# Where the two loads of the gate rows stand in the queue of loads of a hybrid attention layer

## The chip, the cores and the metric

The kernel runs on the 8 cores of one Trainium2 chip. The time is device microseconds (us) of the slowest core. Each core has TensorE (PE, with its weight loads, PEld), VectorE (DVE), ScalarE (ACT), GpSimd (POOL), and SyncE (SP), whose queue issues every DMA of this kernel. A core's transfers are carried by 16 DMA engines.

## The reference

One decoder layer with two attention branches side by side, over 2048 tokens and a width of 1024, all in fp32. Cut to what matters here:

```python
h = rms_norm(x, g_norm[l]) * (1.0 + scale) + shift
proj = h @ w_in[l]
qa, ka, va, za, qb, kb, vb, fb, zb, ga, gb = split_cols(proj, IN_SPLITS)
att_a = sliding_window_gqa_sinks(qa, ka, va, sinks[l])      # 8 heads, window 128
y_a = (att_a * jax.nn.silu(za)) @ w_o_swa[l]
cum = jnp.cumsum(log_sigmoid(fb + b_f[l]), axis=1)
att_b = forgetting_attention(qb, kb, vb, cum)               # 8 heads, all earlier keys
y_b = (att_b * jax.nn.silu(zb)) @ w_o_fox[l]
merged = jax.nn.sigmoid(ga) * y_a + jax.nn.sigmoid(gb) * y_b
x = x + gate * (merged @ w_out[l])
return rms_norm(x, g_final)
```

`ga` and `gb` are the two merge gates, 1024 channels each. What a core's own tokens need of them are "the gate rows".

## The kernel before

Each core owns two blocks of 128 query tokens (c and c + 8 of 16). In a first stage it computes the keys and values of all 2048 tokens, redundantly with the others, and stores them to DRAM. In a second stage, whose order `second_stage()` writes out by hand as one list of steps, it computes the projections of its own tokens, the 8 window heads (list index i = 0 to 7), the 8 forgetting heads (i = 8 to 15), the products with `w_o_swa` and `w_o_fox`, the merge, the product with `w_out` and the last norm. Every engine walks the same list and takes from it the steps that are its own.

The two gates are projected by eight-piece tiles beside the window heads (tiles `g0` to `g3`). Since no room is left in SBUF then, each tile is stored to the DRAM tensor `gate_rows` (L743). The step `load_gates` (L734) brings them back into `gates`: two DMAs of 1024 KB each (L739). SP waits there for two things that are long done by the sixth forgetting head and, as the trace has it, by the third: that the last window head has used its probabilities, and that all four gate tiles are stored. The gates are first used in the step `("gates", 0)`, which stands in `window_products(0)` behind the transpose `("turn_p", last, 2)` of the eighth forgetting head: ACT puts them through a sigmoid at L1422.

A forgetting head h needs:

- its keys, `load_k(h)` (L700): `kA` (1024 KB, L704), `kB` (512 KB, L705) and two rows of forget sums (L706). For h of 2 and more SP first waits until PE has finished the scores of head h - 2, since the key buffer is double. PE waits for them before the head's first score product (L1094, products L1103 and L1104);
- its values, `load_v(h)` (L708, DMA L712): 1024 KB. SP first waits until PE has used the values of head h - 2. PE waits for them before the head's first value product (L1140, products L1142 and L1146).

In the loop of L194 over i, the step i issues the keys of head i + 2 - 8, then (behind the second transpose) the values of head i + 1 - 8. `turn_p` is a transpose of probabilities (PE L1121), copied by ACT (L1403) and split by DVE (L1720). The transpose of group 0 of each head follows a short idle time of PE in nearly every head, which makes it a marker for the period of a head. SP takes its DMAs strictly in the order of the list: one that waits holds back all behind it. Behind the last values in the list come the weights of the output products (`load_unit`, L630).

Of the kernel before, what the change touches and what calls it, by code (L numbers as in the profile page):

```python
# [34 lines left out]
NH = 8  # L35
# [83 lines left out]
def second_stage():  # L119
# [68 lines left out]
    def turn(i, g):  # L188
        order.append(("turn_p", i, g))
        waiting.append((i, g))  # L190
        if len(waiting) > 2:
            value()

    for i in range(NH, last):  # L194
        if i + 2 <= last:
            order.append(("load_k", i + 2 - NH))
        turn(i, 0)
        order.extend([("exp", i, 4), ("score", i + 1, 0), ("score", i + 1, 1), ("exp", i, 5)])
        turn(i, 1)
        order.extend([("load_v", i + 1 - NH), ("exp", i + 1, 0), ("score", i + 1, 2), ("score", i + 1, 3)])  # L200
        turn(i, 2)
        order.extend([("exp", i + 1, 1), ("score", i + 1, 4)])
        if i % 2 == 0:
            order.append(("gate_heads", i // 2 - 1))
        if i == NH + 2:
            order.append(("load_gates",))
        turn(i, 3)
        order.extend([("score", i + 1, 5), ("inverse", i)])
        if NH < i <= NH + WD:

            order.append(("split", U_OA + i - NH - 1))
        if i == last - 1:

            order.extend([("fetch", u) for u in LATE_FETCH])
        turn(i, 4)
        order.append(("exp", i + 1, 2))
        turn(i, 5)
        order.append(("exp", i + 1, 3))
# [37 lines left out]

def build(nc, I, out):
    order = second_stage()

    def numbered(*kinds):  # L260
# [1617 lines left out]
```

## Time and profile before

| | before |
|---|---|
| median of 3 runs | 531.39 us (529.59 to 533.39) |
| the profiled execution, its time | 533.99 us |
| its span, slowest core (core 3) | 532.2 us |
| spans of the 8 cores | 523.1 to 532.2 us |
| PE busy | 462.9 us, 87% |
| DVE busy | 361.3 us, 68% |
| ACT busy | 254.5 us, 48% |
| POOL busy | 178.3 us, 34% |
| DMA queue q1 | 100.63 MB, 63.4% of 16 engines' span |
| chain that ended last | PE 57%, DVE 16%, DMA 8%, ACT 7%, issue 7% |

The time of an execution is the span of its slowest core and about 1.8 us around it. In the profile's rows "idle before <- X" is the time an engine stood still before a row and what the profile thinks released it; "issue" there means that it knows of nothing. A DMA issue's "us to landing" runs from SP's issue to the arrival of its last byte, and so has the time in the queue in it. For the loads of keys, three DMAs on one semaphore, the profile gives no landing; the first score product of a head tells of it where PE stood still before it. The share of DMA is that of the 16 engines, and the granted clock of TensorE ("PEclk") is 1.00 at 2.4 GHz and 0.50 at 1.2 GHz, with values between for a mix.

### The profile page before, as it was taken

How to read it: one execution, taken by the hardware profiler on the slowest of the kernel's cores; microseconds unless marked ns; L12 is line 12 of the kernel's file. 1: busy time of each engine (PE TensorE's matmuls, PEld its weight loads, DVE VectorE, ACT ScalarE, POOL GpSimd, SP SyncE). 2: the span in 40 equal slices, each digit the busy share in tenths (PEclk: the TensorE clock that was granted, in tenths of full speed). 3: DMA queues.
4: the chain of work that ended last, by engine and by line, in shares of the span. 5: the costliest groups of instructions: out<-in, count | busy, mean ns of one | idle time of the engine just before them, and what ended most of it. 6: DMA issues, size and time to landing. Idle time of an engine off the chain costs nothing.

```text
span 532.2 us, 7605 instructions; the slowest of 8 cores (523.1 to 532.2 us)
## 1 busy us (share of the span) xinstructions
PE 462.9 (87%) x2630; PEld 387.3 (73%) x2630; DVE 361.3 (68%) x677; ACT 254.5 (48%) x481; POOL 178.3 (34%) x190
## 2 busy tenths in 40 slices
PE   2356798999999999999899999999969959998892
PEld 0235797999898988999677777777647747786562
DVE  2898775747687768755686545565748848748984
ACT  3223542515050514321735756655649848884432
POOL 2143431011111120131346645667114413257253
PEclk9997898999999999999979999999979979999997
DMA  8996459484758566544534544987699998423731
GB/s 232 329 306 228 130 149 225 115 265 129 219 142 251 144 217 181 142 126 126 197 120 133 172 143 118 278 272 221 187 249 241 317 242 259 159 80 119 241 115 79
DMA packets 54032, 101.12 MB, mean 190 GB/s; under 512 B 5781, under 2 KB 37973, under 8 KB 50134
## 3 DMA queue, kind: packets, MB, share of 16 engines
q1 hardware_dynamic: 53994, 100.63, 63.4%
q8 instruction: 21, 0.34, 0.3%
q14 instruction: 17, 0.14, 0.1%
HBM read 76.35 MB, written 24.26 MB: 189 GB/s over the span
## 4 chain that ended last, share of the span: by engine, by line
PE 57%; DVE 16%; DMA 8%; ACT 7%; issue 7%; POOL 4%; SPq 1%; DVEq 0%; ACTq 0%; POOLq 0%
PE ps L875 11%; PE ps L877 11%; PE ps L876 11%; PE ps L902 7%; PE ps L903 3%; PE ps L1121 3%; DMA ada_w<-in_ada_t 3%; DMA raw<-in_w_values 2%; DVE acc L1463 2%; PE ps L1142 2%; DMA raw<-in_w_units 2%; DVE ada_w L1511 2%; PE ps L1103 2%; ACT p L1393 2%; DVE raw L1782 1%
## 5 line engine op out<-in xcount | busy, mean ns | idle before, releaser
L577 POOL TENSOR_TENSOR wd_lo<-raw,wd_hi 128x512 fp32r<-128x512 f32 (+1 forms) x44 | 71.2, 1618 | 73.2 <-ACT wd_hi L1212 72.5
L902 PE MATMUL ps<-h_ring,wk_hi 128*128 128x512 f32 x224 | 80.6, 402 | 2.2 <-DVE k_sum L1496 2.2
L806 POOL TENSOR_TENSOR k_lo<-k_sum,k_hi 128x256 fp32r<-128x256 f32 x32 | 23.4, 736 | 149.0 <-ACT k_hi L1247 149.0
L1212 ACT ACTIVATE wd_hi<-raw 128x1024 fp32r<-128x1024 f32 x44 | 46.3, 1057 | 41.9 <-PE ps L877 35.0
L577 DVE TENSOR_TENSOR wd_lo<-raw,wd_hi 128x512 fp32r<-128x512 f32 x42 | 35.3, 842 | 45.5 <-ACT wd_hi L1212 45.4
L875 PE MATMUL ps<-wv_hi,h_ring 128*128 128x264 f32 (+1 forms) x224 | 63.9, 285 | 0.0
L876 PE MATMUL ps<-wv_lo,h_ring 128*128 128x264 f32 (+1 forms) x224 | 63.3, 282 | 0.0
L903 PE MATMUL ps<-h_ring,wk_lo 128*128 128x256 f32 x224 | 63.2, 282 | 0.0
L877 PE MATMUL ps<-wv_hi,h_ring 128*128 128x264 f32 (+1 forms) x224 | 63.2, 282 | 0.0
L875 PE MATMUL ps<-wd_hi,h_own 128*128 128x512 f32 (+1 forms) x144 | 58.7, 408 | 3.3 <-DVE wd_lo L577 3.1
L1247 ACT ACTIVATE k_hi<-k_sum 128x256 fp32r<-128x256 f32 x32 | 13.4, 418 | 97.3 <-DMA k_lo_rows<-k_lo 57.9
L876 PE MATMUL ps<-wd_lo,h_own 128*128 128x512 f32 (+1 forms) x144 | 55.9, 388 | 0.0
L877 PE MATMUL ps<-wd_hi,h_own 128*128 128x512 f32 (+1 forms) x144 | 55.9, 388 | 0.0
L902 PEld LDWEIGHTS ps<-h_ring,wk_hi 128*128 128x128 f32 x224 | 42.7, 191 | 11.9 <-DVE k_sum L1496 2.5
L903 PEld LDWEIGHTS ps<-h_ring,wk_lo 128*128 128x128 f32 x224 | 43.0, 192 | 0.0
L1720 DVE TENSOR_TENSOR h_own<-ps,h_own 128x512 fp32r<-128x512 f32 x48 | 32.8, 687 | 14.9 <-ACT h_own L1403 14.7
L1496 DVE TENSOR_REDUCE k_sum<-ps 128x256 f32<-128x512 f32 x32 | 21.5, 687 | 31.3 <-PE ps L903 30.5
L875 PEld LDWEIGHTS ps<-wv_hi,h_ring 128*128 128x128 f32 x224 | 42.2, 188 | 0.2
L876 PEld LDWEIGHTS ps<-wv_lo,h_ring 128*128 128x128 f32 x224 | 42.2, 188 | 0.0
L877 PEld LDWEIGHTS ps<-wv_hi,h_ring 128*128 128x128 f32 x224 | 42.1, 188 | 0.0
L1711 DVE TENSOR_REDUCE part_max<-ps 128x1 f32<-128x512 f32 x48 | 31.6, 681 | 12.6 <-PE ps L1106 11.1
L1403 ACT ACTIVATE h_own<-ps 128x512 fp32r<-128x512 f32 x48 | 28.6, 597 | 19.2 <-PE ps L1121 19.0
(246 smaller groups left out, 1115.7 us busy)
## 6 DMA issues: line engine op xcount, KB each, us to landing
raw<-in_w_units SPq DMA_DIRECT2D x62, 512.0 KB, 5.1
ada_w<-in_ada_t SPq DMA_DIRECT2D x8, 1025.0 KB, 13.7
xt<-in_x_t SPq DMA_DIRECT2D x8, 1024.0 KB, 8.6
k_hi_twice<-k_hi SPq DMA_DIRECT2D x128, 64.0 KB, 2.4
v_parts<-v_st SPq DMA_DIRECT2D x16, 512.0 KB, 3.7
kA<-k_hi_twice SPq DMA_DIRECT2D x8, 1024.0 KB
v<-v_parts SPq DMA_DIRECT2D x8, 1024.0 KB, 8.6
k_lo_rows<-k_lo SPq DMA_DIRECT2D x32, 128.0 KB, 2.5
```

Of the source, the lines that this page charges most:

```text
L577: engine.tensor_tensor(lo[:, cols], raw_of(u)[:, cols], f32(hi[:, cols]), ALU.subtract).then_inc(done, 1)
L806: gp.tensor_tensor(k_lo[:, idx % 2, :], k_sum[:, idx % 2, :], f32(k_hi[:, idx % 2, :]), ALU.subtract).then_inc(k_lo_ready, 1)
L875: nc.tensor.matmul(o, hi, w_hi, start=begin, stop=False)
L876: nc.tensor.matmul(o, hi, w_lo, start=False, stop=False)
L877: return nc.tensor.matmul(o, lo, w_hi, start=False, stop=end)
L902: nc.tensor.matmul(o, wk_hi[:, k, cols], h[:, k, :], start=(k == 0), stop=False)
L903: return nc.tensor.matmul(o[:, 0:PT_], wk_lo[:, k, cols], h[:, k, 0:PT_], start=False, stop=(k == KT - 1))
L1212: nc.scalar.activation(unit_parts(u)[0], raw_of(u), ACT.Copy).then_inc(unit_hi, 1)
L1403: nc.scalar.activation(pt_of(n)[:, :, 0, :], ps[:, turn_bank[key], :].rearrange("p (s t) -> p s t", s=4), ACT.Copy).then_inc(turn_act, 1)
L1496: nc.vector.tensor_reduce(k_sum[:, idx % 2, :], src, AX.X, ALU.add).then_inc(k_summed, 1)
L1711: last = nc.vector.reduce_max(part_max[:, r, c:c + 1], bank, AX.X)
L1720: nc.vector.tensor_tensor(pt_of(n)[:, :, 1, :], ps[:, turn_bank[key], :].rearrange("p (s t) -> p s t", s=4), f32(pt_of(n)[:, :, 0, :]), AL ...
```

## The change

The step `load_gates` moves from the list's index NH + 2 (i = 10, the third forgetting head) to NH + 5 (i = 13, the sixth):

```diff
--- before
+++ after
@@ -202,7 +202,7 @@
         order.extend([("exp", i + 1, 1), ("score", i + 1, 4)])
         if i % 2 == 0:
             order.append(("gate_heads", i // 2 - 1))
-        if i == NH + 2:
+        if i == NH + 5:
             order.append(("load_gates",))
         turn(i, 3)
         order.extend([("score", i + 1, 5), ("inverse", i)])
```

SP alone has a step of that name; the rows of PE, DVE, ACT and POOL are the same in the same order. On SP's queue the place that they leave is between the values of head 3 (the first `v` row) and the keys of head 5 (the `kA` row behind the gates). Before:

```order
L706 DMA kB<-negc_parts 2x2048
L712 DMA v<-v_parts 128x2048
L739 DMA gates<-gate_rows 128x2048 x2
L704 DMA kA<-k_hi_twice 128x2048
L705 DMA kB<-k_lo_rows 64x2048
```

And in the changed kernel, from the same row on:

```order
L706 DMA kB<-negc_parts 2x2048
L712 DMA v<-v_parts 128x2048
L704 DMA kA<-k_hi_twice 128x2048
L705 DMA kB<-k_lo_rows 64x2048
L706 DMA kB<-negc_parts 2x2048
```

The keys of head 5 now follow the values of head 3 at once, and so does all behind them. The place where the gates arrive is at the end of the heads' loads on the same queue, behind the keys of head 7 and between the values of head 6 and of head 7:

```order
 L705 DMA kB<-k_lo_rows 64x2048
 L706 DMA kB<-negc_parts 2x2048
-L712 DMA v<-v_parts 128x2048 x2
+L712 DMA v<-v_parts 128x2048
+L739 DMA gates<-gate_rows 128x2048 x2
+L712 DMA v<-v_parts 128x2048
 L630 DMA raw<-in_w_units 128x1024 x9
```

The values of head 7 and the nine loads of weights now stand behind the gates, where they stood ahead of nothing but each other. No DMA is added or removed, and none changes its size.

## Rows read from the trace of the kernel before

**Rows 1.** Spans and granted clock of four cores.
```profile
core 0: 528.2 us, clock 0.962
...
core 2: 527.9 us, clock 0.962
core 3: 532.2 us, clock 0.959
...
core 6: 528.9 us, clock 0.968
```

**Rows 2.** Windows, core 3: length; busy PE, PEld, DVE, ACT, POOL; PEclk, DMA share, GB/s.
```profile
402.00:412.00 10.00, 9.49 (x57) 6.93 (x57) 8.72 (x19) 9.36 (x22) 4.18 (x5) 1.00 1.02 260
432.00:442.00 10.00, 9.91 (x48) 7.60 (x46) 7.33 (x16) 5.68 (x12) 3.34 (x5) 0.75 0.97 221
452.00:462.00 10.00, 9.41 (x57) 7.07 (x58) 8.46 (x18) 8.59 (x21) 3.78 (x7) 1.00 0.49 187
```

**Rows 3.** Timeline of PE, core 3: start, length, instruction, idle before and releaser.
```profile
404.87 0.63 PE L1121 MATMUL ps<-ident,p 128*128 128x128 f32 x4 [0.37 <-ACT p L1393]
...
415.02 0.63 PE L1121 MATMUL ps<-ident,p 128*128 128x128 f32 x4 [0.36 <-ACT p L1393]
...
424.81 0.63 PE L1121 MATMUL ps<-ident,p 128*128 128x128 f32 x4 [0.37 <-DVE h_own L1720]
...
431.37 0.76 PE L1103 MATMUL ps<-kA,qA_fox 128*128 128x512 f32 x1 [5.45 <-issue]
...
442.26 0.63 PE L1121 MATMUL ps<-ident,p 128*128 128x128 f32 x4 [0.36 <-DVE h_own L1720]
```

**Rows 4.** Timeline of SP's queue, core 3: start of each issue.
```profile
408.23 0.33 SPq L712 DMA_DIRECT2D v<-v_parts  x1
408.65 0.84 SPq L739 DMA_DIRECT2D gates<-gate_rows  x2
412.87 0.32 SPq L704 DMA_DIRECT2D kA<-k_hi_twice  x1
...
418.37 0.33 SPq L712 DMA_DIRECT2D v<-v_parts  x1
...
445.38 9.96 SPq L712 DMA_DIRECT2D v<-v_parts  x2
```

**Rows 5.** DMA issues near 408, 409, 418, 445, 455 us: count, size, us to landing.
```profile
v<-v_parts SPq DMA_DIRECT2D x1, 1024.0 KB, 8.9
gates<-gate_rows SPq DMA_DIRECT2D x1, 1024.0 KB, 11.0
...
gates<-gate_rows SPq DMA_DIRECT2D x2, 1024.0 KB, 12.5
...
v<-v_parts SPq DMA_DIRECT2D x1, 1024.0 KB, 16.1
...
v<-v_parts SPq DMA_DIRECT2D x1, 1024.0 KB, 7.6
...
v<-v_parts SPq DMA_DIRECT2D x1, 1024.0 KB, 5.9
```

**Rows 6.** Timeline of PE, the same place, cores 6, 2 and 0.
```profile
425.51 0.63 PE L1121 MATMUL ps<-ident,p 128*128 128x128 f32 x4 [0.38 <-DVE h_own L1720]
428.90 0.47 PE L1103 MATMUL ps<-kA,qA_fox 128*128 128x512 f32 x1 [2.29 <-ACT p L1393]
438.82 0.63 PE L1121 MATMUL ps<-ident,p 128*128 128x128 f32 x4 [0.37 <-DVE h_own L1720]
...
427.07 0.76 PE L1103 MATMUL ps<-kA,qA_fox 128*128 128x512 f32 x1 [5.92 <-issue]
...
428.31 0.77 PE L1103 MATMUL ps<-kA,qA_fox 128*128 128x512 f32 x1 [4.59 <-issue]
```

**Rows 7.** Timeline, core 3: first values of head 7, first use of the gates.
```profile
467.70 0.63 PE L1142 MATMUL ps<-h_own,v 128*128 128x512 f32 x2
...
468.24 1.06 ACT L1422 ACTIVATE gates<-gates 128x1024 f32<-128x1024 f32 x1
```

## The prediction, made before the changed kernel was run

> **What bounds the kernel now.** I read the spans of the cores first, then a table of windows over the forgetting heads, then PE's timeline there and the queue of loads beside it. PE is the busiest engine over the whole span, but the question is only what it waits for between the third forgetting head and the eighth.
>
> The windows [rows 2] show a stretch in which two things run at their limit at once. From 402 to 412 us PE is busy 9.49 of 10 us, and the DMA engines are busy for all of it (share 1.02) at 260 GB/s. At 432 they still are (0.97). At 452 they are half idle (0.49). So the loads of the heads form one queue that never empties until shortly after 442 us, and anything put into it early delays everything behind it by its own length; what is put behind its end delays little.
>
> PE's timeline on core 3 [rows 3] shows the bill. The marker transposes stand at 404.87, 415.02 and 424.81: a head takes 10.15 us (with the extra transposes of `gate_heads`, even i) or 9.79 us. The next marker is at 442.26, so that head took 17.45 us. In it PE stood idle for 5.45 us, until 431.37, ahead of the first score product of head 5. The profile names no releaser. PE had everything else, and the only load this product needs is the keys of head 5. The rest of the excess is clock: the granted clock is 0.75 from 432 to 442 us [rows 2], a mix of 2.4 and 1.2 GHz, right after PE had stood idle, and the score product at 431.37 takes 0.76 us.
>
> **The gates are what the keys waited for.** On SP's queue [rows 4] the values of head 3 are issued at 408.23, the two gate loads at 408.65 and 409.1, the keys of head 5 at 412.87, the values of head 4 at 418.37. Landings [rows 5]: the values 8.9 us after issue, at 417.1. The first gate load 11.0 after issue, at 419.7. The two together have a median of 12.5, which for two is their mean, so the second took 14.0 and landed at 423.1. The gates thus held the queue for 423.1 - 417.1 = 6.0 us. The keys were there 8.3 us after them (431.37), and the values of head 4 at 418.37 + 16.1 = 434.5.
>
> **The sum, step by step.**
>
> *Removed from its old place.* Everything behind the gates comes 6.0 us earlier. The keys of head 5 land at 431.4 - 6.0 = 425.4. PE is ready for them at 431.37 - 5.45 = 425.9. So the idle time goes, with 0.5 us to spare, and with it the lowered clock. The head then costs what an even one does, 10.15 us, and not 17.45: core 3 gains 7.3 us.
>
> *The other cores*, since the time is that of the slowest [rows 1]. On core 6 [rows 6] the markers are 438.82 - 425.51 = 13.31 us apart, so it gains 13.31 - 10.15 = 3.2 us (idle 2.29, released by the same load although the row names ACT). Cores 2 and 0 stood idle 5.92 and 4.59 us, and gain at least that. This gives core 3 532.2 - 7.3 = 524.9, core 6 528.9 - 3.2 = 525.7, core 0 at most 528.2 - 4.6 = 523.6, core 2 at most 527.9 - 5.9 = 522.0. The slowest would be core 6 at 525.7, which is 6.5 less than 532.2.
>
> *What is late next.* Behind the old place the queue needs, per head, between these bounds. Above: from the values of head 3 to those of head 4, 434.5 - 417.1 = 17.4, less the gates' 6.0, is 11.4 us. Below: from the values of head 4 to those of head 6 (issued 445.38, 7.6 to landing, so 453.0) 18.5 us for two heads, 9.25 each. PE needs about 10.0 a head (the mean of 9.79 and 10.15). I take 10 us, since between ends on both sides of PE's own need the windows show both at their limit at once, and keep the ends: with 9.25 nothing more is late, with 11.4 the keys of each further head come 1.4 us later against PE. For short waits of this kind I charge 0.3 us.
>
> *Put into its new place.* SP issues the gates as soon as the values of head 6 are issued, which PE's progress sets: 445.38 before, 438.1 after. Those values land, counted from the values of head 4 at 434.5 - 6.0 = 428.5, two heads later: 447.0 to 451.3. The gates take 6.0 more: 453.0 to 457.3. The last values, head 7's, came 3.1 us behind a finished neighbour where the queue was full (434.5 - 431.4), so they land at 456.1 to 460.4. They are wanted at 467.70 - 7.3 = 460.4 [rows 7]: 4.3 to 0.0 us to spare. The gates are wanted at 468.24 - 7.3 = 460.9, with 3.6 to 7.9 us to spare. The cover is the half-empty DMA stretch from 452 us on [rows 2]: the gates' 6.0 us fit into its idle share of 5 us per 10 and what follows. Were that cover gone, the last values would be late by what is missing, at a price of one for one. The cost I take is nothing. SP's own issue time (0.84 us for the two, rows 4) moves with them; at the new place SP next waits for PE anyway.
>
> *The rule for bandwidth, beside the row.* The row says that 3 MB of values and gates and 1.5 MB of keys took from 408.23 to 431.37. The Trainium skill ("HBM Reference", Specifications (TRN2)) puts the share of a core at about 358 GB/s while both cores of a pair stream. By that figure, as an estimate, the 4.7 MB would have taken 13.2 us and landed at 421.4, before PE asked for them: no wait, and a change worth nothing. The trace shows the wait and 221 to 260 GB/s at full DMA share, so the measurement decides.
>
> *The total.* In this execution: 533.99 - 6.5 = 527.5 us. The median of the runs, 531.39, is 2.6 us lower than this execution, and which core is slowest in it isn't shown. A slowest core of another run need not have this core's large idle time: the mean over the four cores of the rows is (7.3 + 3.2 + 5.9 + 4.6) / 4 = 5.3 us. Between 5.3 and 6.5 I take 5.9, less 0.3 for the short waits: 5.6. Predicted: 531.39 - 5.6 = 525.8 us.
>
> **The rivals.**
>
> *The queue stays the bound.* The bytes are the same, and if a head's loads take 11.4 us against PE's 10, the wait returns in three short pieces ahead of the heads 5 to 7: 3 x 1.4 - 0.5 = 3.7 us. For it: DMA shares near 1.0 with the gates and after them. Against: 9.25 us a head in the last two. Core 3 would gain 7.3 - 3.7 = 3.6: 527.8 us. Chance 0.17.
>
> *The keys of head 5 come late for another reason*, and the gates' bytes were carried in gaps: no gain, 531.4. For it: the profile names no releaser of the wait, and gives the keys no landing. Against: 6.0 us of gates lie between two landings of a queue that shows no gaps. Chance 0.05.
>
> *Slower: the last values.* Head 7's values now wait for 2 MB of gates, and the nine weight loads behind them too. PE would stand idle ahead of the first value product of head 7, with the lowered clock after it as at 431.37. The whole gain is used up when they land 7.3 us later than wanted, at 467.7; slower by 1% (5.3 us) from 473.0 on, which is 12.6 us behind my latest estimate. For it: nothing but the new order. The price at that point: 536.7 us. Chance 0.04.
>
> *My forecast*, the wait gone and nothing in its place: 0.74, its own range 524.1 (the full 7.3 of core 3) to 527.0.
>
> **How the numbers follow.** What a measurement of this kernel can tell from no change is about 1%, or 5.3 us, so faster means below 526.1. The forecast's 5.6 is just over that line: of its 0.74 I put 0.53 on the faster side and 0.21 within. The queue-bound case gives 0.02 faster and 0.15 same, the third case 0.05 same, the last 0.04 slower. That is 0.55 faster, 0.41 same, 0.04 slower. The range reaches from 523.6 (7.3 and half a microsecond) to 529.6, which takes in the queue-bound case and half of what lies between it and no change.
>
> **What would show each step.** In the changed kernel's PE timeline the idle time ahead of head 5's first score should be under 0.5 us and all heads from the third on 9.6 to 10.2 us long, with a granted clock of 1.00. The values of head 4 should land about 11 us after issue in place of 16.1. The gates should land 7 or more us ahead of the first sigmoid, and head 7's first value product should follow without idle time. The first long wait of the forgetting heads, ahead of head 2, is untouched. New idle times ahead of the first scores of heads 6 and 7 speak for the queue; one ahead of head 7's first values for the slower case. An idle time of some 5 us ahead of head 5 that is still there would make the prediction wrong.

## The result, and the profile after

| | before | after |
|---|---|---|
| median of 6 runs | 532.92 us (529.59 to 537.82) | 527.93 us (524.77 to 543.05) |
| ratio after / before | | 0.989, 95% interval 0.9843 to 0.9938 |
| profiled execution: time, span of the slowest core | 533.99, 532.2 us (core 3) | 527.15, 525.3 us (core 4) |
| mean span of the 8 cores | 527.1 us | 521.2 us |

The ratios here and below leave a few disturbed executions out, the medians don't. The changed kernel is faster by 1.1%, and the interval excludes no change. In the two profiled executions the mean core gained 5.9 us.

The spans and clocks of the changed kernel, as in [rows 1]:

```profile
core 3: 522.6 us, clock 0.969
core 4: 525.3 us, clock 0.966
...
core 6: 515.3 us, clock 0.974
core 7: 523.6 us, clock 0.970
```

PE's timeline on core 4, the new slowest, with the markers of heads 1 to 5 and the first score products of heads 2 and 5 (start, length, instruction, idle before and releaser):

```profile
389.23 0.63 PE L1121 MATMUL ps<-ident,p 128*128 128x128 f32 x4 [0.60 <-DVE h_own L1720]
...
396.57 0.76 PE L1103 MATMUL ps<-kA,qA_fox 128*128 128x512 f32 x1 [6.24 <-issue]
...
406.87 0.63 PE L1121 MATMUL ps<-ident,p 128*128 128x128 f32 x4 [0.37 <-ACT p L1393]
...
417.01 0.63 PE L1121 MATMUL ps<-ident,p 128*128 128x128 f32 x4 [0.36 <-ACT p L1393]
...
426.82 0.63 PE L1121 MATMUL ps<-ident,p 128*128 128x128 f32 x4 [0.38 <-DVE h_own L1720]
...
427.75 0.40 PE L1103 MATMUL ps<-kA,qA_fox 128*128 128x512 f32 x1
...
436.82 0.63 PE L1121 MATMUL ps<-ident,p 128*128 128x128 f32 x4 [0.36 <-DVE h_own L1720]
```

The first score of head 5 (427.75) follows its marker at once, at the high clock (0.40 us in place of 0.76), and the head takes 436.82 - 426.82 = 10.0 us where core 3 took 17.45 [rows 3]. What is left is the wait ahead of head 2, which the change didn't touch: 6.24 us here, 1.5 to 6.2 us on the eight cores, and the lowered clock behind it (0.76 us for the product at 396.57 in place of 0.40).

The windows on core 4, columns as in [rows 2]:

```profile
402.00:412.00 10.00, 9.57 (x58) 7.01 (x56) 8.93 (x19) 9.57 (x22) 4.42 (x6) 1.00 0.84 270
422.00:432.00 10.00, 9.48 (x56) 6.92 (x55) 8.35 (x18) 8.79 (x22) 2.98 (x5) 1.00 0.84 265
432.00:442.00 10.00, 9.41 (x57) 7.05 (x56) 8.48 (x19) 8.59 (x23) 3.75 (x7) 1.00 0.77 260
442.00:452.00 10.00, 9.41 (x56) 6.97 (x56) 8.37 (x18) 8.79 (x22) 2.98 (x5) 1.00 0.99 330
```

The DMA share of this core is now 0.77 to 0.84 from 402 to 442, where the same core had 0.98 to 1.01 before, and the granted clock stays at 1.00. The full window is the last one, where the gates now are. The queue isn't relieved on every core, though: the others are at 0.78 to 1.02 in this stretch, and core 3's stays full (0.99 to 1.02). At the new place, SP's queue, the landings and the first uses on core 4:

```profile
439.93 0.32 SPq L712 DMA_DIRECT2D v<-v_parts  x1
440.66 0.93 SPq L739 DMA_DIRECT2D gates<-gate_rows  x2
449.56 0.32 SPq L712 DMA_DIRECT2D v<-v_parts  x1
```
```profile
gates<-gate_rows SPq DMA_DIRECT2D x1, 1024.0 KB, 9.5
...
gates<-gate_rows SPq DMA_DIRECT2D x2, 1024.0 KB, 10.7
v<-v_parts SPq DMA_DIRECT2D x1, 1024.0 KB, 7.0
```
```profile
462.26 0.62 PE L1142 MATMUL ps<-h_own,v 128*128 128x512 f32 x2
462.80 1.06 ACT L1422 ACTIVATE gates<-gates 128x1024 f32<-128x1024 f32 x1
```

The second gate load took 2 x 10.7 - 9.5 = 11.9 us from about 441.1, so the gates were there at 453.0 and head 7's values at 449.56 + 7.0 = 456.6. They are used at 462.8 and 462.3: 9.8 and 5.7 us to spare.

One core did otherwise. On core 3 the queue was slower than PE:

```profile
420.48 0.47 PE L1103 MATMUL ps<-kA,qA_fox 128*128 128x512 f32 x1 [1.22 <-ACT p L1393]
...
431.83 0.48 PE L1103 MATMUL ps<-kA,qA_fox 128*128 128x512 f32 x1 [1.22 <-ACT p L1393]
...
437.31 0.71 PE L1142 MATMUL ps<-h_own,v 128*128 128x512 f32 x2 [1.88 <-DMA v<-v_parts]
```

PE waited 1.2 us ahead of heads 5 and 6 each and 1.9 us for the values of head 5. No other core waited there. The values of heads 4 and 5 on this core, their issues and landings, and the window between:

```profile
411.70 0.32 SPq L712 DMA_DIRECT2D v<-v_parts  x1
...
422.71 0.33 SPq L712 DMA_DIRECT2D v<-v_parts  x1
```
```profile
v<-v_parts SPq DMA_DIRECT2D x1, 1024.0 KB, 12.2
...
v<-v_parts SPq DMA_DIRECT2D x1, 1024.0 KB, 14.5
```
```profile
422.00:432.00 10.00, 8.29 (x50) 6.17 (x49) 7.94 (x17) 8.32 (x19) 3.75 (x6) 1.00 0.99 238
```

### The profile page after: what moved, and what is told of

The parts are those of the page before. It is cut to its first block, busy times and chain, and to the rows that moved or that the text cites. A ratio compares the mean times of both kernels' runs of the same rounds, so it can differ in the third digit from the quotient of the medians.

```text
span 525.3 us, 7601 instructions; the slowest of 8 cores (515.3 to 525.3 us)
## 1 busy us (share of the span) xinstructions
PE 458.3 (87%) x2626; PEld 383.2 (73%) x2630; DVE 358.7 (68%) x677; ACT 253.5 (48%) x481; POOL 179.1 (34%) x190
## 4 chain that ended last, share of the span: by engine, by line
PE 53%; DVE 19%; DMA 9%; ACT 7%; issue 6%; POOL 3%; SPq 1%; ACTq 0%; DVEq 0%; POOLq 0%
PE ps L875 11%; PE ps L877 11%; PE ps L876 11%; PE ps L902 6%; DMA raw<-in_w_units 4%; DMA xt<-in_x_t 4%; DVE ada_w L1511 3%; DVE acc L1463 3%; PE ps L1121 3%; PE ps L903 3%; PE ps L1142 2%; ACT p L1393 2%; PE ps L1103 1%; ACT wd_hi L1212 1%; ACT h_own L1403 1%
## 5 line engine op out<-in xcount | busy, mean ns | idle before, releaser
L902 PE MATMUL ps<-h_ring,wk_hi 128*128 128x512 f32 x224 | 79.3, 397 | 2.2 <-DVE k_sum L1496 2.2
L1720 DVE TENSOR_TENSOR h_own<-ps,h_own 128x512 fp32r<-128x512 f32 x48 | 32.8, 687 | 14.5 <-ACT h_own L1403 14.3
L1121 PE MATMUL ps<-ident,p 128*128 128x128 f32 x224 | 34.2, 276 | 2.8 <-DVE h_own L1720 2.1
## 6 DMA issues: line engine op xcount, KB each, us to landing
ada_w<-in_ada_t SPq DMA_DIRECT2D x8, 1025.0 KB, 13.3
```

Of the source, the lines that this page charges most:

```text
L902: nc.tensor.matmul(o, wk_hi[:, k, cols], h[:, k, :], start=(k == 0), stop=False)
L1121: last = nc.tensor.transpose(ps[:, turn_bank[key], s * P:(s + 1) * P], p[:, i % 2, a:a + P], ident[:])
L1720: nc.vector.tensor_tensor(pt_of(n)[:, :, 1, :], ps[:, turn_bank[key], :].rearrange("p (s t) -> p s t", s=4), f32(pt_of(n)[:, :, 0, :]), AL ...
```

## The experiments

The theory: the 2 MB of gates stood in a full queue ahead of head 5's keys, and cost PE what they delayed those; behind the head loads nothing is late. Its rivals: the queue stays the bound and the wait comes back in pieces; the wait had another cause than the gates' bytes; the new place has a wait of its own.

| kernel | median, us | ratio to before | 95% interval |
|---|---|---|---|
| changed kernel, beside the next three | 527.44 | 0.988 | 0.9838 to 0.9923 |
| one gate load in the third head, one in the sixth | 530.05 | 0.995 | 0.9917 to 0.9983 |
| gates in the seventh head | 528.73 | 0.9918 | 0.9888 to 0.9948 |
| changed, and values of head 1 early | 528.61 | 0.9909 | 0.9875 to 0.9942 |
| gates in the fourth head | 532.77 | 0.9982 | 0.9935 to 1.0029 |
| gates in the fifth head | 534.73 | 0.9987 | 0.9941 to 1.0032 |
| changed, and a spare copy of 2 MB at the old place | 543.08 | 1.015 | 1.0065 to 1.0235 |
| changed, and spare copies of 4 MB at the new place | 549.26 | 1.0267 | 1.0195 to 1.034 |
| changed kernel, beside the next two | 532.6 | 0.9922 | 0.9882 to 0.9962 |
| changed, and keys of head 2 early | 523.45 | 0.9784 | 0.9732 to 0.9836 |
| changed, and keys of head 2 and values of head 1 early | 526.25 | 0.9794 | 0.9722 to 0.9866 |
| gates at the old place, keys of head 2 early | 531.13 | 0.9906 | 0.9864 to 0.9949 |

**The changed kernel again.** No edit.

> The changed kernel itself, beside the others of this group. Theory 1 (the 2 MB of gates stood in a full queue ahead of head 5's keys, and nothing is late at the new place): 5 to 6.5 us under the kernel before; on nearly all cores no idle time ahead of head 5's first score, and head 7's values at least 3 us ahead of their use. Rival (the queue stays the bound, so the wait comes back in pieces): idle pieces of 1 to 2 us ahead of the heads 5 to 7 on most cores, gain under 3.6 us.

Measured 0.988, and 0.9922 in a third group. Ahead of head 5 no core was idle; core 7 waited 0.6 and 1.1 us ahead of heads 6 and 7. The pieces of the queue-bound rival exist, on one core of eight in each of these two executions, and in the third profile (beside the early keys) on none.

**Where the gates stand.** Two kernels move the step by one and by two heads only; the second has NH + 4 where the first has this:

```diff
-        if i == NH + 2:
+        if i == NH + 3:
             order.append(("load_gates",))
```

> Both gate loads in the fourth head, one later than before: they stand ahead of the keys of head 6 in place of head 5. Theory 1 (a full queue): the idle time of 2 to 6 us moves to the first score of head 6, none ahead of head 5, and the time is that of the kernel before within 1.5 us (0 to 3 us under it, if the queue has caught up a little by then). If the place in the list did not matter: the time of the changed kernel.

> Both gate loads in the fifth head, ahead of the keys of head 7. Theory 1: idle time ahead of head 7's first score, and since the queue runs a little faster than PE (9.25 us a head against 10) shorter than before, 1 to 5 us; 1 to 4 us under before. If the place did not matter: the time of the changed kernel, 5 to 6 us under before.

The wait goes where the gates go. With the gates in the fourth head, core 3's timeline:

```profile
433.44 0.63 PE L1121 MATMUL ps<-ident,p 128*128 128x128 f32 x4 [0.37 <-DVE h_own L1720]
...
439.01 0.77 PE L1103 MATMUL ps<-kA,qA_fox 128*128 128x512 f32 x1 [4.47 <-issue]
```

That is the first score of head 6; over the eight cores the idle time there is 0.6 to 4.5 us, and none stands ahead of head 5. With the gates in the fifth head, core 5's timeline:

```profile
442.29 0.63 PE L1121 MATMUL ps<-ident,p 128*128 128x128 f32 x4 [0.38 <-DVE h_own L1720]
...
449.11 0.76 PE L1103 MATMUL ps<-kA,qA_fox 128*128 128x512 f32 x1 [5.72 <-issue]
```

This is the first score of head 7; 1.0 to 5.7 us on the eight cores, none ahead of heads 5 and 6. Both kernels take the time of before (intervals across 1). That rules out "the keys of head 5 were late for another reason". For the fifth head I had expected a shorter wait and 1 to 4 us gained, since the queue would have caught up. The idle time in its profile is a little shorter in the mean of the cores (3.5 us against 4.3 before, and 2.4 with the gates in the fourth head), but the time didn't fall (0.9987).

**Half the gates.** The step carries which of the two loads it issues:

```diff
-        if i == NH + 2:
-            order.append(("load_gates",))
+        if i in (NH + 2, NH + 5):
+            order.append(("load_gates", int(i > NH + 2)))
...
-                        for b in range(2):
+                        for b in what:
```

> One of the two gate loads stays in the third head, the other goes to the sixth. Theory 1: 3 us of queue ahead of head 5's keys in place of 6, so the idle time there is 2.5 to 3 us on a core that had 5.5, and none on one that had 2.3; the clock falls on some cores only; 3 to 4 us under before. If the gates' bytes were carried in gaps: no difference from the changed kernel or from before.

Three of eight cores still waited ahead of head 5 (1.8, 2.8 and 3.6 us), where all eight did before and one at most did with both loads moved; core 5 waited 2.0 us ahead of head 7. The median lies 3.1 us under before in its group, the changed kernel's 5.7. Half the bytes bring about half the gain, as a queue would have it, though the two intervals overlap a little.

**Other bytes at the old place.** The gates are late, and 2 MB nobody reads are copied from DRAM to DRAM in their stead:

```diff
+        if i == NH + 2:
+            order.append(("copy_spare",))
...
+                    elif step == "copy_spare":
+                        for b in range(2):
+                            sp.dma_start(spare_d[b], vd[b, :, :, :].rearrange("p n c -> p (n c)")).then_inc(spare_copied, 16)
```

> Gates in the sixth head, and at their old place in the third head a copy of 2 MB from DRAM to DRAM that nobody reads. Theory 1 (bytes in the queue, whatever they are): the idle time ahead of head 5's first score is back at 2 to 6 us and more, since the copy also writes to HBM; the time is that of before or up to 2 us above. If it was something of the gates themselves (their place in SBUF, their store): the time of the changed kernel.

The wait is back on all cores, 3.9 to 8.1 us; core 7's timeline (a line number is 8 higher here):

```profile
431.56 0.63 PE L1129 MATMUL ps<-ident,p 128*128 128x128 f32 x4 [0.38 <-DVE h_own L1728]
...
440.73 0.76 PE L1111 MATMUL ps<-kA,qA_fox 128*128 128x512 f32 x1 [8.07 <-issue]
```

So it is bytes in the queue and nothing of the gates themselves. The size was off: 1.5% above before where I had said 2 us at most. A copy inside DRAM holds the queue longer than a load of as many bytes. On core 3 the values of head 3 landed at 403.76 + 7.9 = 411.7, and the two copies after them took:

```profile
spare_rows<-v_parts SPq DMA_DIRECT2D x1, 12.0
...
spare_rows<-v_parts SPq DMA_DIRECT2D x2, 14.3
```

The second was issued about 404.7 and took 2 x 14.3 - 12.0 = 16.6 us, so the copies were done at 421.3: 9.6 us of queue, where the gates had 6.0.

**The room at the new place.** The same step four times, at NH + 5 behind the gates:

> Gates in the sixth head and 4 MB of DRAM to DRAM copies that nobody reads behind them, ahead of the values of head 7. Theory 1 gives head 7's values 5 to 8 us of room in the changed kernel's trace; 4 MB take about 12 us of queue, so they land 5 to 8 us late, PE waits that long ahead of head 7's first value product, and the time is 5 to 10 us above the changed kernel, about that of before. If the room is larger than the trace tells: the time of the changed kernel.

Core 7, the first values of head 7:

```profile
482.15 1.19 PE L1150 MATMUL ps<-h_own,v 128*128 128x512 f32 x2 [19.98 <-DMA v<-v_parts]
```
```profile
v<-v_parts SPq DMA_DIRECT2D x1, 1024.0 KB, 32.7
```

All cores waited there, 14.4 to 20.0 us, and the kernel is slower than before by 2.7%. The slower rival is thus a real mechanism at this very place; it was only not reached, since 2 MB of gates leave 5.7 us and these copies took more than twice the 12 us I had put for them: the values landed 26 us later after their issue than in the changed kernel (32.7 against 7.0 us).

**Behind everything.** The gates in the seventh head (`i == NH + 6`), behind head 7's values:

> Both gate loads in the seventh head, behind the values of head 7. Theory 1: nothing stands behind them but weights; same time as the changed kernel within 1 us, head 7's values land about 3 us earlier after their issue, and the gates, issued near 450 us, land 2 to 4 us ahead of the first sigmoid or 1 to 2 us late, without PE waiting for it. Rival (a late gate load costs what it is late): 1 to 3 us above the changed kernel.

The median is 1.3 us above that of the changed kernel in the group, with intervals that overlap: no difference that this can tell. In the profile of its slowest core (core 2) the second gate load was issued at about 453.0 and took 2 x 10.0 - 9.2 = 10.8 us, so the gates landed at 463.8 us, half a microsecond ahead of the sigmoid at 464.31. It works, with next to no room on this core, where the sixth head left 9.8 us on core 4 of the changed kernel.

**The wait that is left.** Three kernels go at the wait ahead of head 2. The first loads the values of head 1 in the seventh window head, so that they don't stand behind head 2's keys:

```diff
-        order.extend({1: [("load_k", 0)], 3: [("load_v", 0)], 5: [("load_k", 1)]}.get(i, []))
+        order.extend({1: [("load_k", 0)], 3: [("load_v", 0)], 5: [("load_k", 1)], 6: [("load_v", 1)]}.get(i, []))
...
-        order.extend([("load_v", i + 1 - NH), ("exp", i + 1, 0), ("score", i + 1, 2), ("score", i + 1, 3)])
+        order.extend([("load_v", i + 1 - NH)] * (i > NH) + [("exp", i + 1, 0), ("score", i + 1, 2), ("score", i + 1, 3)])
```

> Gates in the sixth head as in the changed kernel, and the values of head 1 loaded in the seventh window head in place of the first forgetting head. Theory 1 says that the loads behind head 2's keys share the queue with them, and that 1 MB less issued at 382 us shortens the one wait that is left, ahead of head 2 (2.3 to 6.2 us in the changed kernel), by 1 to 3 us, and makes head 3's keys land 3 us earlier: 1.5 to 4 us under the changed kernel. If the queue serves strictly in order, head 2's keys, issued first, gain nothing, and the time is that of the changed kernel within 1 us.

Nothing gained (0.9909 beside 0.988). Taking bytes away from behind the keys doesn't help them, as with a queue that serves in order.

The second issues the keys themselves earlier, ahead of the last gate tile's store:

```diff
-            order.extend([("score", NH, 4), ("score", NH, 5)])
+            order.extend([("score", NH, 4), ("score", NH, 5), ("load_k", 2)])
...
-        if i + 2 <= last:
+        if NH < i <= last - 2:
```

> Gates in the sixth head, and head 2's keys issued right behind the last scores of head 0, ahead of the store of the last gate tile in place of behind it. In the changed kernel that store is issued at 377.1 and head 2's keys at 377.6 us on core 3, while PE has done the last score of head 0 by 376.6. If the wait ahead of head 2 is the queue's (what stands ahead of its keys is 0.5 MB of stores), it shrinks by the 1 us of earlier issue and up to 2 us of queue: 1 to 3 us under the changed kernel. If head 2's keys are slow for another reason (all cores load at once, the bytes behind them share the engines): 1 us at most.

> As before, and head 1's values loaded in the seventh window head as well. If the queue serves in order, head 2's keys gain nothing more over the kernel with early keys alone (within 1 us), since the values stood behind them; if what stands behind shares the engines with them, another 1 to 2 us.

> The changed kernel once more, as the measure for the two beside it: 5 to 6.5 us under the kernel before, idle time ahead of head 2 between 1.5 and 6 us on every core and none ahead of head 5 on nearly all.

Much more than expected: 0.9784 beside the control's 0.9922, some 7 us. The expectation had compared PE's row of core 4 with SP's of core 3. On one core, core 7 of the control, the rows are:

```profile
379.46 0.50 PE L1103 MATMUL ps<-kA,qA_fox 128*128 128x512 f32 x1
```
```profile
384.54 0.38 SPq L743 DMA_DIRECT2D gate_rows<-g_st  x1
384.97 0.46 SPq L704 DMA_DIRECT2D kA<-k_hi_twice  x1
```

The last score of head 0 is issued at 379.46, its keys are free within a microsecond, and yet head 2's were issued only at 384.97: SP stood at the store of the last gate tile and waited for ACT to fill the tile, as SP's waits on this core between 372 and 392 us show (engine and line, waited for; total, times, longest):

```profile
SPq L743 <- ACT g_st L1349: 7.8, 1, 7.8
```

With the early keys, core 5:

```profile
380.50 0.33 SPq L704 DMA_DIRECT2D kA<-k_hi_twice  x1
...
384.83 0.38 SPq L743 DMA_DIRECT2D gate_rows<-g_st  x1
```
```profile
393.06 0.63 PE L1121 MATMUL ps<-ident,p 128*128 128x128 f32 x4 [0.59 <-DVE h_own L1720]
...
402.69 0.63 PE L1121 MATMUL ps<-ident,p 128*128 128x128 f32 x4 [0.37 <-ACT p L1393]
...
412.84 0.63 PE L1121 MATMUL ps<-ident,p 128*128 128x128 f32 x4 [0.36 <-ACT p L1393]
```

The keys now go 4.3 us ahead of the store, and the stretch from the marker of head 1 to that of head 2 takes 9.6 us: no wait stands in it. No core waited ahead of head 2 in this profile; in its place some waited up to 1.8 us at later heads. Adding the early values changes nothing (0.9794). The kernel with late gates and early keys thus beats both kernels of the study.

The last kernel has the early keys with the gates at their old place, so that it differs from it by this study's change alone:

> Head 2's keys early as before, but the gates back in the third head: the change of this study taken away from the faster kernel. If a wait on a full queue is what the gates cost, the waits do not simply add: PE reaches head 5 earlier, since it no longer stood idle ahead of head 2, while the queue is as long as ever, so the idle time ahead of head 5 grows from 2 to 6 us to 5 to 10 us, and the time is within 3 us of the kernel before and 7 to 12 us above the kernel with early keys and late gates. If the two waits are separate costs: about 5.5 us under the kernel before and 5.5 us above the one with both.

0.9906 beside 0.9784, each against before in its own group: the gates' move is worth 1.2% here, about 6.5 us, much as it is without the early keys. Core 3, the markers of heads 1 and 4 and the first score of head 5:

```profile
393.20 0.63 PE L1121 MATMUL ps<-ident,p 128*128 128x128 f32 x4 [0.59 <-DVE h_own L1720]
...
422.78 0.63 PE L1121 MATMUL ps<-ident,p 128*128 128x128 f32 x4 [0.38 <-DVE h_own L1720]
...
430.29 0.76 PE L1103 MATMUL ps<-kA,qA_fox 128*128 128x512 f32 x1 [6.41 <-issue]
```

The waits ahead of head 5 are 0.3 to 7.7 us with a mean of 4.5, against 4.3 before. I had favoured the other outcome, that the queue would take back what the first wait gave up. It doesn't: the queue has moved forward together with PE. From the marker of head 1 to the first score of head 5 a core took 40.2 us before, in the mean of the eight, and 36.3 here. So the two waits are separate costs.

## Why the prediction was right

*The old place.* Right in mechanism and size. The idle time ahead of head 5 had a mean of 4.3 us over the cores before and 0.15 after. The stretch from the marker of head 4 to that of head 5 got 5.8 us shorter in the mean, nearly all of the mean core's 5.9 us; what of it isn't idle time goes with the lowered clock in that stretch [rows 2]. I had put the mean core at 5.3 from four rows.

*Which core is slowest next.* The sum had core 6 at 525.7 us; the slowest was core 4 at 525.3. That the number fits is partly luck: which core is slowest differs from one execution to the next. In the profile of the changed kernel it is the core that came to head 1 last (marker at 389.23) and waited longest ahead of head 2 (6.24 us). In both repeats it is again the core that came to head 1 last (389.6 and 392.8 us), with a wait ahead of head 2 of only 3.2 and 3.1 us. The sum took both, for each core, as they were in the one profile of before.

*What is late next.* Too narrow. I took 10 us a head for the queue, between 9.25 and 11.4. On core 3 of the changed kernel the values of heads 4 and 5 landed 12.2 and 14.5 us after issue (issued 411.70 and 422.71, so at 423.9 and 437.2), 13.3 us apart, beyond my upper bound. The queue-bound rival was true of that core, and 4.3 us of waits is what it cost, with a granted clock of 0.83 from 432 to 442 us behind them. On the slowest core, core 4, the values of head 4 landed 6.4 us after issue where I had said about 11. It came out even because the slow core wasn't the slowest one.

*The new place.* Right that nothing is late, and the room was larger than worked out: 5.7 us for head 7's values (I had 0.0 to 4.3), 9.8 us for the gates (3.6 to 7.9). The spare copies show that the slower rival would have come if the room had been used up.

*The total.* 5.6 us of 531.39 is a ratio of 0.9895, and 0.989 was measured. Before itself came out at 532.92 over six runs, so 527.93 stands 2.1 us above the 525.8 predicted. It is inside the stated range, but above the 527.0 that I had given my own main case, and above the 526.1 that I had drawn as the line for faster with a chance of 0.55. A gain this close to what can be told from nothing could have come out on either side of that line.

*The figure of 358 GB/s a core* (the Trainium skill, "HBM Reference", Specifications (TRN2)) gave, as an estimate, no wait and a change worth nothing. The runs went by the trace, but my reason was too coarse in two points. The estimate began at the issue of head 3's values, as if nothing stood ahead of them, though they took 8.9 us to land. And a core doesn't move 221 to 260 GB/s throughout at full share. The window of core 3 before that holds most of the gates is:

```profile
412.00:422.00 10.00, 9.57 (x56) 7.04 (x55) 8.97 (x20) 9.59 (x22) 5.33 (x7) 1.00 1.02 351
```

The gates' 2.1 MB in 6.0 us are 350 GB/s, close to the Trainium skill's figure, while the keys' 1.6 MB in the 8.3 us behind them are 190. So the gates cost about what that figure gives for their bytes; what goes slower is the keys, whose second load goes to 64 partitions only. No run here tells which of the keys' loads is the slow one.

## What to carry to other kernels

A transfer that is wanted late but issued early isn't free when the queue behind it is full: it delays each transfer behind it by its own length, and the price falls due at the first consumer with less room than that. Look for the point where the DMA share falls below full, and put it there, but ahead of its own use. And look at what holds the queue's issuing engine: a load that could have gone 5 us earlier stood behind a store that waited, and to move it ahead was worth as much as the move of the gates (0.9906 alone, against 0.988 to 0.992 for the gates alone, and 0.9784 for both).

## What the runs showed of the hardware

A DRAM to DRAM copy holds the queue longer than a load of the same size, 1.6 to 2.2 times as long here. With 4 MB of copies ahead of them, head 7's values took 32.7 us to land, against 7.0 in the changed kernel: 26 us for 4 MB. At the old place 2 MB of copies took 9.6 us on core 3. The 2 MB of gates had cost 6.0.

How fast the same queue is served differs much from core to core in one execution. From 422 to 432 us core 3 moved 238 GB/s at a DMA share of 0.99, and core 4 moved 265 at 0.84; head 4's values took 12.2 us to land on core 3 and 6.4 on core 4, the time in the queue included. All eight cores load at once, and what sorts them wasn't tried.
